# FFN1's first two down phases: seven products of quarter size in place of eight, weights fetched later

## The edit

The down product of a block, for tiles 1 to 8, is taken in four pairs p of tiles. h is split in 2 by 2 parts (halves of the block's chunks by the two tiles), the down weights of a quarter likewise (halves of the chunks by two halves of 256 columns), and seven products of 9 or 8 matmuls with 256 columns replace eight; tile 0 stays as it was. VectorE makes the combinations of h in place and into slots of the feed weights' ring (E, F, D1, D2), those of the down weights in each quarter (T4, T3, N1, S6, S7), and adds the banks to the residual pieces in nine passes of 256 columns for a pair of tiles, with two copies of ScalarE. All nine residual buffers are loaded ahead. The feed weights of the next block come into the ring only in and after the last quarter. Part of the diff:

```diff
+KAPPA = 0.5 / ALPHA
+BATCHES = ((0, 1), (1, 5), (5, 9))
+def piece_slot(n):
+    return n % 36 % NR
...
+        hE = [[sb(f"hE_{s}_{i}", [128, 9, 2, 128], BF16, at["Y"] + 2816 + 14336 * s + 6912 * i) for i in range(2)] for s in range(3)]
+        hF = [[sb(f"hF_{s}_{i}", [128, 9, 128], BF16, at["Y"] + 2816 + 14336 * s + 6912 * i + 4608) for i in range(2)] for s in range(3)]
+        dT = [sb(f"dT_{s}", [128, 3, 9, 256], BF16, at["Y"] + 2816 + 14336 * s) for s in range(3)]
...
+        def next_m(fb):
+            return 2 * FFN1.pair0[fb + 1]
+        def ef_of(fb, p):
+            s = (next_m(fb) + (0 if p < 2 else 2)) % 3
+            return hE[s][p % 2], hF[s][p % 2]
+        def dt_of(fb):
+            return dT[(next_m(fb) + 1) % 3]
+        def h_parts(fb, p):
+            K = FFN1.blocks[fb]
+            return [hT1[:, K * j:K * j + K, (1 + 2 * p + i) * 128:(2 + 2 * p + i) * 128] for i in range(2) for j in range(2)]
+        def d_parts(fb, q):
+            K = FFN1.blocks[fb]
+            return [dr1[:, q % 2, K * j:K * j + K, 256 * k:256 * k + 256] for j in range(2) for k in range(2)]
...
+            def down_product(fb, q, p, s):
+                K = FFN1.blocks[fb]
+                E, F_ = ef_of(fb, p)
+                T = dt_of(fb)
+                h11, h12, h21, h22 = h_parts(fb, p)
+                b11, b12, b21, b22 = d_parts(fb, q)
+                left = {"A1": h22, "A2": E[:, :, 0], "A3": F_, "A4": h12, "B1": E[:, :, 1], "B2": h11, "B3": h21}[s]
+                right = {"A1": T[:, 0], "A2": b22, "A3": T[:, 2], "A4": b21, "B1": b11, "B2": T[:, 1], "B3": b12}[s]
+                b = 2 * p + (s[0] == "B")
+                if s == "A1":
+                    take(b)
+                    PE.wait_ge(wd, (fb, q, "T4"))
+                elif s == "B1":
+                    take(b)
+                    PE.wait_ge(hd, (fb, p, "E"))
+                elif s == "A2":
+                    PE.wait_ge(dheld, (fb, q, p, "S4"))
+                elif s == "B2":
+                    PE.wait_ge(wd, (fb, q, "T3"))
+                    PE.wait_ge(down, (fb, q, p, "X"))
+                elif s == "A3":
+                    PE.wait_ge(wd, (fb, q, "N1"))
+                    PE.wait_ge(hd, (fb, p, "F"))
+                    PE.wait_ge(dheld, (fb, q, p, "S5"))
+                elif s == "B3":
+                    PE.wait_ge(wd, (fb, q, "S6"))
+                    PE.wait_ge(hd, (fb, p, "D1"))
+                    PE.wait_ge(down, (fb, q, p, "B2"))
+                else:
+                    PE.wait_ge(wd, (fb, q, "S7"))
+                    PE.wait_ge(hd, (fb, p, "D2"))
+                    PE.wait_ge(down, (fb, q, p, "A3"))
+                for c in range(K):
+                    i = e.matmul(bank[b][:, 0:256], left[:, c, :], right[:, c, :], start=(c == 0 and s in ("A1", "B1")), stop=(c == K - 1),
+                                 skip_group_check=True)
+                mm.by(i, ("dn", fb, q, p, s))
+                if s == "A4":
+                    busy[b] = ((down, (1, fb, q, 1 + 2 * p)),)
+                elif s == "B3":
+                    busy[b] = ((down, (1, fb, q, 2 + 2 * p)),)
             def down1(fb):
                 PE.wait_ge(prod, FFN1.last_prod(FFN1.pair0[fb + 1] - 2))
                 if fb < 2:
-                    for n, (q, t) in enumerate((q, t) for q in range(4) for t in FFN1.tiles):
-                        down_group(fb, q, t, n % 8)
+                    for q in range(4):
+                        down_group(fb, q, 0, 3)
+                        for g in range(2):
+                            for s in STEPS:
+                                for p in (2 * g, 2 * g + 1):
+                                    down_product(fb, q, p, s)
...
+            def down_copies(fb):
+                ACT.wait_ge(prod, FFN1.last_prod(FFN1.pair0[fb + 1] - 1))
+                for q in range(4):
+                    for g in range(2):
+                        for s, name in (("A1", "S4"), ("A2", "S5")):
+                            for p in (2 * g, 2 * g + 1):
+                                if s == "A1" and (q, g) != (0, 0):
+                                    ACT.wait_ge(down, (fb, q - (g == 0), (p + 2) % 4, "R1X"))
+                                elif s == "A2" and (q, p) != (0, 0):
+                                    ACT.wait_ge(down, (fb, q if p else q - 1, p - 1 if p else 3, "R2Y"))
+                                ACT.wait_ge(mm, ("dn", fb, q, p, s))
+                                dst = dS4[p % 2] if s == "A1" else dS5
+                                dheld.by(e.activation(dst[:], bank[2 * p][:, 0:256], AF.Identity, scale=-KAPPA if s == "A1" else KAPPA),
+                                         (fb, q, p, name))
...
+            def h_combine(fb, p, which):
+                E, F_ = ef_of(fb, p)
+                h11, h12, h21, h22 = h_parts(fb, p)
+                K = FFN1.blocks[fb]
+                DVE.wait_ge(prod, FFN1.last_prod(FFN1.pair0[fb + 1] - 1))
+                if which in ("E", "F"):
+                    DVE.wait_ge(mm, last_key(FFN1, next_m(fb) - 1 if p > 1 else next_m(fb) - 3))
+                if which == "E":
+                    t0 = (1 + 2 * p) * 128
+                    hd.by(e.tensor_tensor(E[:, 0:K].rearrange("p k a t -> p k (a t)"), hT1[:, 0:K, t0:t0 + 256],
+                                          hT1[:, K:2 * K, t0:t0 + 256], ALU.add), (fb, p, "E"))
+                elif which == "F":
+                    hd.by(e.scalar_tensor_tensor(F_[:, 0:K], h11, -1.0, h22, ALU.mult, ALU.subtract), (fb, p, "F"))
+                elif which == "D1":
+                    DVE.wait_ge(hd, (fb, p, "E"))
+                    hd.by(e.tensor_tensor(h21, h11, h21, ALU.subtract), (fb, p, "D1"))
+                else:
+                    DVE.wait_ge(hd, (fb, p, "E"))
+                    hd.by(e.tensor_tensor(h12, h22, h12, ALU.subtract), (fb, p, "D2"))
+            def d_combine(fb, q, name):
+                b11, b12, b21, b22 = d_parts(fb, q)
+                T, K = dt_of(fb), FFN1.blocks[fb]
+                DVE.wait_ge(d_in[q % 2], (fb, q))
+                step = {"T4": "A1", "T3": "B2", "N1": "A3"}.get(name)
+                if step:
+                    DVE.wait_ge(mm, ("dn", fb, q - 1, 3, step) if q else last_key(FFN1, next_m(fb) - 2))
+                else:
+                    DVE.wait_ge(mm, ("down", 1, fb, q, 0))
+                    DVE.wait_ge(wd, (fb, q, "T3" if name == "S6" else "T4"))
+                if name == "T4":
+                    i = e.tensor_tensor(T[:, 0, 0:K], b11, b21, ALU.subtract)
+                elif name == "T3":
+                    i = e.tensor_tensor(T[:, 1, 0:K], b22, b12, ALU.subtract)
+                elif name == "N1":
+                    i = e.tensor_tensor(T[:, 2, 0:K], b11, b22, ALU.add)
+                elif name == "S6":
+                    i = e.tensor_tensor(b12, b11, b12, ALU.add)
+                else:
+                    i = e.tensor_tensor(b21, b21, b22, ALU.add)
+                wd.by(i, (fb, q, name))
+            def down_step(fb, q, g, s):
+                two = (2 * g, 2 * g + 1)
+                x = {p: dS4[p % 2] for p in two}
+                n1 = {p: piece_of(FFN1, fb, q, 1 + 2 * p) for p in two}
+                r1 = {p: rp1[piece_slot(n1[p])] for p in two}
+                r2 = {p: rp1[piece_slot(n1[p] + 1)] for p in two}
+                lo, hi = slice(0, 256), slice(256, 512)
+                def add_bank(p, dst, kappa, key, before):
+                    DVE.wait_ge(mm, ("dn", fb, q, p, s))
+                    DVE.wait_ge(down, (fb, q, p, before))
+                    down.by(e.scalar_tensor_tensor(dst, bank[2 * p + (s[0] == "B")][:, 0:256], kappa, dst, ALU.mult, ALU.add), key)
+                if s == "B1":
+                    for p in two:
+                        DVE.wait_ge(mm, ("dn", fb, q, p, s))
+                        DVE.wait_ge(dheld, (fb, q, p, "S4"))
+                        down.by(e.scalar_tensor_tensor(x[p][:], bank[2 * p + 1][:, 0:256], KAPPA, x[p][:], ALU.mult, ALU.add), (fb, q, p, "X"))
+                    for p in two:
+                        DVE.wait_ge(rp_in[piece_slot(n1[p])], n1[p])
+                        DVE.wait_ge(rp_in[piece_slot(n1[p] + 1)], n1[p] + 1)
+                        DVE.wait_ge(down, (fb, q, p, "X"))
+                        down.by(e.tensor_tensor(r2[p][:, lo], r2[p][:, lo], x[p][:], ALU.add), (fb, q, p, "R2X"))
+                        down.by(e.tensor_tensor(r1[p][:, hi], r1[p][:, hi], x[p][:], ALU.add), (fb, q, p, "R1X"))
+                elif s == "A2":
+                    for p in two:
+                        DVE.wait_ge(dheld, (fb, q, p, "S5"))
+                        DVE.wait_ge(down, (fb, q, p, "R1X"))
+                        down.by(e.tensor_tensor(r1[p][:, hi], r1[p][:, hi], dS5[:], ALU.add), (fb, q, p, "R1Y"))
+                        down.by(e.tensor_tensor(r2[p][:, hi], r2[p][:, hi], dS5[:], ALU.add), (fb, q, p, "R2Y"))
+                elif s == "B2":
```

(128 more changed lines are left out.)

## What the kernel has to compute

```python
def swiglu_ffn(x, w_gate, w_up, w_down):
    h = jax.nn.silu(x @ w_gate) * (x @ w_up)      # D_MODEL 2048, D_FF 5632
    return h @ w_down

x = layer_norm(DEEPNORM_ALPHA * x + 0.5 * swiglu_ffn(x, ffn1 weights), ln1)     # FFN1: the part that is changed
u = x @ w_in + b_in                                # then attention | convolution
x = layer_norm(DEEPNORM_ALPHA * x + concat(attn, conv) @ w_out + b_out, ln2)
x = layer_norm(DEEPNORM_ALPHA * x + 0.5 * swiglu_ffn(x, ffn2 weights), ln3)
```

## Where the time went without the edit

| | before |
|---|---|
| time, median of 3 (lowest to highest) | 2269.7 us (2269.53 to 2271.93) |
| profiled execution's own time | 2271.31 us |
| span of the profile (slowest core) | 2270.3 us |
| spans of the eight cores | 2254.0 to 2270.3 us |
| granted TensorE clock by core | 0.991 to 0.995 |
| busy: PE, PEld | 2193.9 us (97%), 1240.6 us (55%) |
| busy: DVE, ACT, POOL | 1218.3 us (54%), 544.2 us (24%), 126.4 us (6%) |
| DMA | 270.06 MB, 119 GB/s mean |

### Its profile

The page is one execution under the profiler, slowest core; times in us unless marked ns, Lnnn a source line. Parts: engine busy times, 40 slices in busy tenths (PEclk is TensorE's granted clock), DMA queues, the critical chain, the costliest instruction groups (busy, mean ns, idle before and its releaser), DMA issues.

```text
span 2270.3 us, 37264 instructions; the slowest of 8 cores (2254.0 to 2270.3 us)
## 1 busy us (share of the span) xinstructions
PE 2193.9 (97%) x13640; PEld 1240.6 (55%) x13640; DVE 1218.3 (54%) x2193; ACT 544.2 (24%) x1332; POOL 126.4 (6%) x211
## 2 busy tenths in 40 slices
PE   6999999999999999999999998999999999999997
PEld 4777744677754577454555444344444444444443
DVE  2665621366631366578776547777766666200027
ACT  0222200122200122446656426211112111010111
POOL 1000000000000000000022300000000000000000
PEclk9999999999999999999999999999999999999999
DMA  9576468346669355725346680466554445883444
GB/s 157 81 117 116 75 160 217 80 75 112 118 148 224 105 105 101 205 79 131 67 105 136 112 183 1 96 145 127 117 111 89 81 92 93 171 203 72 93 94 167
DMA packets 61810, 270.06 MB, mean 119 GB/s; under 512 B 6976, under 2 KB 10048, under 8 KB 41536
## 3 DMA queue, kind: packets, MB, share of 16 engines
q0 software_dynamic: 24336, 165.29, 41.9%
q1 hardware_dynamic: 37296, 102.39, 13.8%
HBM read 389.34 MB, written 43.59 MB: 191 GB/s over the span
## 4 chain that ended last, share of the span: by engine, by line
PE 82%; DVE 7%; DMA 5%; issue 3%; ACT 2%; POOL 0%; DVEq 0%; SPq 0%; ACTq 0%; POOLq 0%
PE ps L463 47%; PE ps L480 14%; PE ps L496 11%; PE ps L694 3%; PE ps L660 2%; DMA w<-w1g 2%; PE ps L565 2%; PE ps L651 1%; DVE rl L1420 1%; DMA w<-w1u 1%; DVE stt L1244 1%; PE ps L507 1%; ACT junk L809 1%; ACT e L861 1%; DVE s L1259 1%
## 5 line engine op out<-in xcount | busy, mean ns | idle before, releaser
L463 PE MATMUL ps<-x,w 128*128 128x288 bf16 (+1 forms) x5760 | 820.0, 305 | 14.9 <-DVE f_g L1029 7.4
L463 PEld LDWEIGHTS ps<-x,w 128*128 128x128 bf16 x5760 | 565.2, 98 | 261.9 <-issue 22.1
L463 PE MATMUL ps<-M,w 128*128 128x512 bf16 x1408 | 311.7, 379 | 0.8
L496 PE MATMUL ps<-d,h 128*128 128x512 bf16 x1408 | 304.1, 379 | 0.0
L480 PE MATMUL ps<-dring,hT 128*128 128x512 bf16 x1224 | 264.5, 379 | 0.0
L463 PEld LDWEIGHTS ps<-M,w 128*128 128x128 bf16 x1408 | 137.1, 98 | 169.1 <-issue 5.0
L496 PEld LDWEIGHTS ps<-d,h 128*128 128x128 bf16 x1408 | 137.8, 98 | 166.1
L480 PEld LDWEIGHTS ps<-dring,hT 128*128 128x128 bf16 x1224 | 119.8, 98 | 144.0
L760 ACT ACTIVATE f_S<-ps 128x288 f32<-128x288 f32 (+1 forms) x128 | 60.7, 475 | 573.1 <-PE ps L463 571.5
L1085 DVE SCALAR_TENSOR_TENSOR rp<-ps,rp 128x512 f32<-128x512 f32 x72 | 49.7, 692 | 212.9 <-PE ps L480 175.1
L766 ACT ACTIVATE f_S<-ps 128x288 f32<-128x288 f32 (+1 forms) x128 | 60.8, 475 | 368.6 <-PE ps L463 364.7
(11 more groups left out here) (169 smaller groups left out, 1916.5 us busy)
## 6 DMA issues: line engine op xcount, KB each, us to landing
w<-w2g POOLq DMA_DIRECT2D x22, 1024.0 KB, 8.7
w<-w2u POOLq DMA_DIRECT2D x22, 1024.0 KB, 8.2
w<-w1g POOLq DMA_DIRECT2D x21, 1024.0 KB, 9.8
w<-w1u POOLq DMA_DIRECT2D x21, 1024.0 KB, 9.7
d<-w2d POOLq DMA_DIRECT2D x12, 1792.0 KB, 13.0
park<-rp SPq DMA_DIRECT2D x72, 256.0 KB, 4.4
r<-park SPq DMA_DIRECT2D x13, 1024.0 KB, 20.2
wring<-win POOLq DMA_DIRECT2D x26, 512.0 KB, 6.9
```

The lines of the kernel that those rows point to most:

```text
L463: i = e.matmul(bank[b][:, 0:F.width], w[:, k, :], x[:, k, :], start=(k == 0 and s in ("A1", "B1")), stop=(k == 7), skip_group_check=True)
L496: i = e.matmul(bank[b][:, :], h2[c][:, (t - 1) * 128:t * 128], w[:, c - c0, :], start=(c == 0), stop=(c == 43))
```

## Timing with the edit

Change in run time: +1.3%.

| | before | changed |
|---|---|---|
| time, median (lowest to highest) | 2270.8 us (2269.5 to 2490.1), 4 runs | 2388.1 us (2291.4 to 2575.6), 4 runs |
| ratio | | 1.0133, 95% interval 1.0069 to 1.0197 |
| profiled execution's own time | 2271.3 us | 2291.4 us |
| spans of the eight cores | 2254.0 to 2270.3 us | 2268.7 to 2290.1 us |
| median core | 2264.8 us | 2278.4 us |

The medians of the first row hold runs in which one die (four of the eight cores) ran at a lower clock, as runs of any kernel here do at times; the ratios leave them out. The change made the kernel slower by about 1.3%, 30 us by the ratio; in the profiled execution it is 20 us on the slowest core and 13.6 on the median one.

A forecast was written before the change was run, and what follows sets the result against it. TensorE, busy without a gap in both down phases, was taken as the bound: 2269.7 us less 26 saved by smaller matmuls plus 27 of new idle gives 2270 us, range 2256 to 2284.

The forecast's parts named there:

- The gain, 26 us: Both down phases, tiles 1 to 8: 256-column matmuls at 0.109 us replace 512-column ones at about 0.216; some 26 us gained.
- VectorE's work in the quarters: Each down phase: VectorE's queued work idles TensorE about 6 us in the first quarter, about 1.7 us in three later ones.
- a pass of 256 columns takes 0.42 us and a combination about 1.3: VectorE, per quarter: 36 passes of 256 columns at about 0.42 us, five down-weight combinations at about 1.3 us.
- The feed weights, 2.5 us a phase, 5 in all: At phase end: feed weights issued some 4 us before it need 9.7 us to land; VectorE waits, about 2.5 us.
- Together 13 to 15 us a phase, 27 us in all: Both down phases: sum of the added idle from VectorE's quarters and the feed weights, nearly cancelling the gain.

## Review

### Why the prediction was wrong

The prediction was 2270 us, no change, with 2256 to 2284 as its range; the kernel got slower by a factor of 1.0133 (1.0069 to 1.0197), about 2300 us, and 2291.4 in the profiled execution. The main cause of the slowdown is that three waits of TensorE, with stretches at half clock behind some of them, cost 39.1 us on the median core where the smaller products save 25.8. Forecast were 27 us of it: the wait for the feed weights was taken at half its price, and one wait, for down weights that come late beside the residual pieces, was not in the sum at all.

- **The gain, 26 us: right.** With all three waits taken away (combinations cut to their first chunk, the second feed product's combinations moved later, the late down weights cut to one chunk) the down phases took 125.9 and 112.5 us on the median core, where the kernel before takes 139.9 and 124.3: 25.8 us. In the changed kernel's own clean stretches 18 matmuls of 256 columns take 1.97 us, 0.109 us each. The Trainium skill, "TensorE: Matmul & The Clock Gate", section "Wait — 56ns, not 53.3ns?", gives columns divided by 2.4 GHz plus about 2.5 ns at full clock; for 256 columns that is an estimate of 109.2 ns, and the trace agrees with 109.
- **VectorE's work in the quarters, some 22 us of idle (three times 1.7 us and once 6 in each phase): right, in part by luck.** With the combinations cut to a ninth or an eighth the phases got 19.9 us shorter. On core 6 of the changed kernel the first quarter of each phase idles 5.9 and 5.2 us, in three gaps each, and each later quarter 1.2 to 1.4 us ahead of the product B3, whose bank VectorE reads late: 19.0 us in all. So the idle was put 3 us too high, and half clock behind the longest of these gaps (2.64 and 2.58 us), which had no term, made up for much of it. That a pass of 256 columns takes 0.42 us and a combination about 1.3 was read rightly (418 and 1351 ns). What decides is the order in the line, not the load: VectorE is busy 95.8 of 141.9 us.
- **The feed weights, 2.5 us a phase, 5 in all: the mechanism right, the size half.** With only VectorE's first combinations of the second feed product moved behind its first reads of the banks, both feed stages fell back to the before's 219.5 and 137.2 us, from 224.2 and 142.7: 10.2 us. The fetch was issued about 3 us before the phase ended and took 9.6 us on core 6, about as forecast, and the gap there was 3.07 and 3.61 us; on the other cores the two gaps together came to 6.0 to 9.4 us. And shortly behind the first gap of core 6 the granted clock was 0.50, 1.2 GHz, for 3 us, which the sum had no term for:

```profile
431.20:434.30 3.10, 0.03 (x1) 0.02 (x1) 1.73 (x3) 0.41 (x1) 0.00 (x0) 1.00 1.02 231
434.30:435.60 1.30, 1.29 (x11) 1.05 (x12) 1.19 (x3) 0.02 (x1) 0.00 (x0) 0.98 1.02 221
435.60:438.60 3.00, 3.00 (x14) 1.87 (x13) 0.91 (x2) 1.01 (x3) 0.00 (x0) 0.50 1.02 252
```

- **The step that failed: "Together 13 to 15 us a phase, 27 us in all".** It left the down weights out. The change fetches those of the third and fourth quarter only when the last residual piece of the quarter between has landed; on core 6 the fetch of the first phase's third quarter is issued at 336.2 us, 12.3 us after TensorE has begun the second quarter; TensorE then waits 1.10 us for it, 2.88 us for the fourth quarter's, and 5.40 us in the second phase. With the two other costs taken away, cutting that fetch to one chunk shortened the phases by another 9.1 us (247.5 to 238.4 us together). On the slowest core of the changed kernel this wait is 9.4 us, on the others 0 to 3.4, which goes with the slowest core losing 19.8 us (2270.3 to 2290.1) where the median one lost 13.6. The kernel before moved the same pieces and down weights without TensorE ever waiting in the phases. There too a load and a store issued with the fetch took 19.8 us, but the fetch waits for TensorE alone, and no wait of TensorE came of it. I had read the diff's new wait and gave it no price.
- **It is not a wait to be simply dropped.** With it removed alone the kernel took 1.0141 of the time before (1.0117 to 1.0166): loads and stores of 256 KB took 19 to 20 us while the 2304 KB fetch was in flight, and TensorE waited 6.7 to 22.0 us for a weight combination that stood, in VectorE's line, behind the late piece. A fetch in smaller parts was not tried.

The stages of the median core give -25.8 (smaller products) + 19.8 (combinations) + 10.2 (feed weights) + 9.1 (down weights) = +13.3 us; measured 13.6 for the whole core. The 19.8 are the phases' 267.3 us in the changed kernel less the 247.5 with the combinations cut and the feed edit in, which alone had brought them to 265.0. As the terms are steps from one kernel to the next, their sum has to come out; it shows what each step is worth in the order taken. The kernels behind the first, second and last term leave work out, so they price the waits and are no kernels to use: the best that leaves nothing out took 1.0039 of the time before (1.0014 to 1.0063). What stays open is the changed kernel's second time behind the ratio, 2318.5 us, whose two slowest cores had a mean granted clock of 0.972 and 0.975 where the traced one had 0.987 or more; no trace of it exists, so how much of the ratio above 1.009 lies in such stretches was not shown.

### What to carry to other kernels

When TensorE is full, a scheme that trades its time for VectorE's must be costed by position: for each bank or operand, what stands ahead of it in the other engine's line, not that engine's share of busy time. A wait for a transfer that stands ahead of an urgent read in an engine's line costs what is left of the landing time, and here some half clock behind it; moving it behind that read, without any other change, gave back all 10.2 us. And each new wait in a queue's program is a term of the sum: shorter stages and bursts of loads and stores leave a large fetch less room, and here one of the two was late whichever was put first.

### What the runs showed of the hardware

- In or after short gaps TensorE's granted clock fell to its lower level, 1.2 GHz, though not each time: behind 2.64 us of idle 36 matmuls took 5.67 us where the same 36 take 4.09 at full clock, and the window was at 0.52; behind 5.40 us a group took 5.77 us for 3.40; but behind 2.88 us at 393.3 us the clock stayed at 1.00. Windows of core 6 of the changed kernel:

```profile
302.60:306.00 3.40, 3.40 (x17) 2.39 (x18) 3.40 (x6) 0.00 (x0) 0.00 (x0) 0.52 0.00 0
...
393.30:395.00 1.70, 1.70 (x8) 0.77 (x8) 1.70 (x2) 0.00 (x0) 0.00 (x0) 1.00 0.39 102
...
751.60:755.50 3.90, 3.88 (x10) 1.36 (x10) 1.96 (x2) 0.00 (x0) 0.00 (x0) 0.50 0.62 123
```

So a gap of 2.6 to 2.9 us cost anything from the gap alone to the gap and 1.6 us, and that of 5.4 us cost 7.8.
- With the down weights' fetch no longer held back, two loads and four stores of 256 KB on the SP queue, issued beside a fetch of 2304 KB on the POOL queue, took 19 to 20 us, as long as the fetch (20.2 us). The Trainium skill, "DMA: Bandwidth & Descriptors", section "Queues, rings and completion order", says that each DMA engine takes turns between its queues and drains a whole packet before it switches. The trace agrees: from 366 to 377 us, with both queues full, they moved nearly the same number of packets, 98 and 90, but 1.81 and 0.18 MB, since a packet of the fetch holds some 18 KB and one of a piece 2 KB. So the small transfers had a tenth of the bytes until the fetch was through:

```profile
q0 software_dynamic: 98, 1.81, 91.7%
q1 hardware_dynamic: 90, 0.18, 6.2%
```

Columns: packets, MB, share; q0 is the POOL queue's, q1 the SP queue's.
